# Top-k search state in one-column values, and VectorE products that read one operand from PSUM

**Trace summary.** The page is one execution under the profiler, slowest core; times in us unless marked ns, Lnnn a source line. Parts: engine busy times, 40 slices in busy tenths (PEclk is TensorE's granted clock), DMA queues, the critical chain, the costliest instruction groups (busy, mean ns, idle before and its releaser), DMA issues. The chain is left out here.

```text
span 1283.4 us, 23412 instructions; the slowest of 8 cores (1258.2 to 1283.4 us)
## 1 busy us (share of the span) xinstructions
PE 1184.3 (92%) x8722; PEld 1136.8 (89%) x8722; DVE 917.8 (72%) x1518; ACT 578.7 (45%) x1044; POOL 840.5 (65%) x594
## 2 busy tenths in 40 slices
PE   2989999999999999999999997997977998689998
PEld 1889999999999999999999996876865778689997
DVE  4976675677768877777777768389988546976675
ACT  4544444444444534444444455331234545356662
POOL 1588877899986699999989954410233204449972
PEclk9988888999999999999999997998767788889999
DMA  7222212222223122222222222120132018447772
GB/s 216 84 99 99 95 71 99 71 98 101 100 101 126 67 100 99 99 100 99 99 100 100 97 70 67 36 82 33 50 104 99 33 49 267 145 164 263 262 260 87
DMA packets 22497, 140.91 MB, mean 110 GB/s; under 512 B 3070, under 2 KB 4430, under 8 KB 7282
## 3 DMA queue, kind: packets, MB, share of 16 engines
q1 hardware_dynamic: 22386, 139.43, 31.3%
HBM read 137.55 MB, written 1.65 MB: 108 GB/s over the span
## 5 line engine op out<-in xcount | busy, mean ns | idle before, releaser
L569 POOL TENSOR_TENSOR f1w_lo<-f1raw,f1w_hi 128x512 fp32r<-128x512 f32 x224 | 321.9, 1437 | 70.5 <-ACT f1w_hi L471 54.8
L306 PE MATMUL f1ps<-f1xs_lo,f1w_hi 128*128 128x260 f32 x1248 | 360.6, 289 | 8.0 <-DVE f1xs_lo L301 4.5
L308 PE MATMUL f1ps<-f1xs_hi,f1w_hi 128*128 128x260 f32 x1248 | 359.5, 288 | 0.0
L307 PE MATMUL f1ps<-f1xs_hi,f1w_lo 128*128 128x260 f32 x1248 | 359.2, 288 | 0.0
L1175 POOL TENSOR_TENSOR w_lo<-raw,w_hi 128x1024 fp32r<-128x1024 f32 (+2 forms) x77 | 195.5, 2550 | 242.6 <-ACT w_hi L1539 242.3
L569 POOL TENSOR_TENSOR f1w_lo<-f1ts,f1w_hi 128x512 fp32r<-128x512 f32 x160 | 230.5, 1441 | 59.4 <-ACT f1w_hi L471 49.6
L306 PEld LDWEIGHTS f1ps<-f1xs_lo,f1w_hi 128*128 128x128 f32 x1248 | 243.5, 195 | 10.5 <-issue 3.9
L308 PEld LDWEIGHTS f1ps<-f1xs_hi,f1w_hi 128*128 128x128 f32 x1248 | 243.9, 195 | 0.0
L307 PEld LDWEIGHTS f1ps<-f1xs_hi,f1w_lo 128*128 128x128 f32 x1248 | 243.8, 195 | 0.0
L306 PE MATMUL f1ps<-f1h_lo,f1w_hi 128*128 128x260 f32 x704 | 203.8, 289 | 6.2 <-DVE xT L643 6.2
L307 PE MATMUL f1ps<-f1h_hi,f1w_lo 128*128 128x260 f32 x704 | 202.8, 288 | 0.0
(11 more groups left out here) (337 smaller groups left out, 2211.3 us busy)
## 6 DMA issues: line engine op xcount, KB each, us to landing
raw<-in_w_stream SPq DMA_DIRECT2D x48, 1024.0 KB, 5.9
f1raw<-in_w_up SPq DMA_DIRECT2D x44, 1024.0 KB, 5.3
f1raw<-in_w_down SPq DMA_DIRECT2D x22, 1024.0 KB, 5.2
raw<-in_w_down SPq DMA_DIRECT2D x8, 896.0 KB, 5.5
xT<-in_x SPq DMA_DIRECT2D x8, 520.0 KB, 10.2
raw<-in_w_down SPq DMA_DIRECT2D x4, 1024.0 KB, 6.2
out_y<-x_own SPq DMA_DIRECT2D x4, 144.0 KB
out_kv<-kvT SPq DMA_DIRECT2D x1, 520.0 KB
```

The lines of the kernel that those rows point to most:

```text
L306: nc.tensor.matmul(out, w_hi, x_lo, start=first, stop=False)
L307: nc.tensor.matmul(out, w_lo, x_hi, start=False, stop=False)
L308: return nc.tensor.matmul(out, w_hi, x_hi, start=False, stop=final)
L569: nc.gpsimd.tensor_tensor(slot(w_lo, j), source(j), slot(w_hi, j).bitcast(F32), ALU.subtract)\
```

**Timings so far.**

- three runs, median: 1271.27 us (1270.85 to 1298.77)
- profiled execution, span of the slowest core: 1283.4 us (the eight cores: 1258.2 to 1283.4)
- TensorE matmul busy: 1184.3 us (92%)
- VectorE busy: 917.8 us (72%)
- GpSimd busy: 840.5 us (65%)
- ScalarE busy: 578.7 us (45%)

**Reference program.**

```python
def dsa_attend(q, q_idx, w_idx, t_pos, k, v, k_idx, top_k):
    L = k.shape[1]
    s_pos = jnp.arange(L, dtype=jnp.int32)
    rel = jax.nn.relu(jnp.einsum('bqhd,bsd->bqhs', q_idx, k_idx))
    score = jnp.einsum('bqhs,bqh->bqs', rel, w_idx).astype(jnp.float32) * IDX_SCALE
    adm = (s_pos[None, :] // CHUNK) <= (t_pos[:, None] // CHUNK)
    score = jnp.where(adm[None], score, -jnp.inf)
    _, sel = lax.top_k(score, top_k)
    ...

def mix_output(attn, hm, mo, g_a, g_b, g_mnorm, w_ba, w_bb, w_out):
    ...
    hm = hm.reshape(B, T, H * dv).astype(mo.dtype) * g_mnorm * jax.nn.sigmoid(mo)
    y = jax.nn.sigmoid(g_a) * (attn @ w_ba) + jax.nn.sigmoid(g_b) * (hm @ w_bb)
    return y @ w_out
```

**Patch.** The state of the search (sign, candidate, count) was handled in two-column tiles, one column for the prompt rows and one for the sample rows, with three dependent steps after each count: keep, key, candidate. Now each column is handled by an operation of its own, the limits are constants in the instruction, and the candidate is updated directly: the candidate with its bit flipped is prepared beside the count, and what depends on the count is one comparison and one combination. Outside the search, the read-outs of the gate, output, up and down tiles go to PSUM banks that are not in use, and the products and sums read one operand there; the scaling of aq reads PSUM too. In the FFN, Silu writes its result to SBUF. The root of the last norms goes to PSUM as well.

```diff
@@ -999,8 +999,9 @@
         tops, prev, prev_c, row_d = M.low("tops", [1, 3, ROWS]), M.low("prev", [1, ROWS]), M.low("prev_c", [ROWS, 1]), \
             M.low("row_d", [ROWS, 2 * NT])
         Gt, dec, gws = M.low("Gt", [P, 4, ROWS]), M.low("dec", [P, 2, NT]), M.low("gws", [P, 2, HM])
-        neg, neg_top, key, cand, keep = (M.low("sel_" + n, [P, 2], I32) for n in ("neg", "neg_top", "key", "cand", "keep"))
-        cnt, need, want = (M.low("sel_" + n, [P, 2]) for n in ("cnt", "need", "want"))
+        neg, neg_low, cand, flipped, lose = (M.low("sel_" + n, [P, 2], I32) for n in
+                                             ("neg", "neg_low", "cand", "flipped", "lose"))
+        cnt, need = (M.low("sel_" + n, [P, 2]) for n in ("cnt", "need"))
         nm, sm, inv = (M.low("att_" + n, [P, HA + 1]) for n in ("nm", "sm", "inv"))
         den, iv, ss, rs, sc = (M.low("ml_" + n, [P, 2, HM]) for n in ("den", "iv", "ss", "rs", "sc"))
         root_mark = M.low("root_mark", [1, 2])
@@ -1008,7 +1009,7 @@
 
         rows_at = xT_at + FT * 2 * NO * 4
         ya, yb = (M.at(n, [P, 2, NO], rows_at + j * 2 * NO * 4) for j, n in enumerate(("ya", "yb")))
-        r1, r2, r3 = (M.at(n, [P, NO], rows_at + (4 + j) * NO * 4) for j, n in enumerate(("r1", "r2", "r3")))
+        r1, r2 = (M.at(n, [P, NO], rows_at + (4 + j) * NO * 4) for j, n in enumerate(("r1", "r2")))
         row_mask, row_dead = row_c[:, 0:P], row_c[:, P:2 * P]
         pick = row_c[:, 2 * P:2 * P + 2 * HM * P].rearrange("r (n p) -> r n p", p=P)
         dec_at = 2 * P + 2 * HM * P
@@ -1016,6 +1017,7 @@
         ps = psum(nc, mem, "m_ps", [P, 8, 512])
         ps_m = ps[:, 2:8].rearrange("p (s b) n -> p s (b n)", b=2)
         rms = [ps[:, 2, 0:HALF], ps[:, 3, 0:HALF], ps[:, 4, 0:NO]]
+        ya_p, yb_p, r3 = ps[:, 4:6, 0:NO], ps[:, 3, 0:NO], ps[:, 3, NO:2 * NO]
         ps_sums = ps[:, 5, 0:NT]
 
         w_in = early_in + [sem(f"w_in{n}") for n in range(2, 4)]
@@ -1085,8 +1087,8 @@
             return {"index": lambda: (ikw, kvT)[i][:, OWN], "mk": lambda: mk[:, i, OWN],
                     "mv": lambda: mv[:, 2 * x + i, OWN], "iq": lambda: iq[:, i], "mq": lambda: mq[:, i],
                     "aq": lambda: aq[:, 2 * x + i], "og": lambda: og[:, 2 * x + i],
-                    "sig": lambda: sig[:, 2 * x + i], "up": lambda: (ya, yb)[i][:, x % 2],
-                    "out": lambda: ya[:, i], "down": lambda: ya[:, i]}[kind]()
+                    "sig": lambda: sig[:, 2 * x + i], "up": lambda: yb_p if i else ya_p[:, x % 2],
+                    "out": lambda: ya_p[:, i], "down": lambda: ya_p[:, i]}[kind]()
 
         def norm_parts(c, k):
             if c == 2:
@@ -1571,7 +1573,7 @@
                     if kind == "branch":
                         n = 2 * x + i
                         act.wait_ge(y_ok, n + 1)
-                        s_.activation(y_hl[:, n, 0:NO], ya[:, n % 2], ACT.Copy).then_inc(yh_ok, 1)
+                        s_.activation(y_hl[:, n, 0:NO], ya_p[:, n % 2], ACT.Copy).then_inc(yh_ok, 1)
                     if (kind, x, i) in (("out", 0, 0), ("down", 0, 0)):
 
                         n = int(kind == "down")
@@ -1580,7 +1582,7 @@
                         square(0, 2 * x + i)
                     if kind == "up" and i == 0:
                         own_done(act, p, 0)
-                        s_.activation(ya[:, x % 2], ya[:, x % 2], ACT.Silu).then_inc(silu_ok, 1)
+                        s_.activation(ya[:, x % 2], ya_p[:, x % 2], ACT.Silu).then_inc(silu_ok, 1)
                     if kind == "down" and x % 3 == 2:
                         square(1, 2 * (x // 3) + i)
 
@@ -1714,7 +1716,7 @@
 
                 def sums(o, x):
                     act.wait_ge(rin_ok, x + 1)
-                    s_.activation(r3[:], r2[:], ACT.Sqrt).then_inc(rt_ok, 1)
+                    s_.activation(r3, r2[:], ACT.Sqrt).then_inc(rt_ok, 1)
                     if x == 0:
                         for k in range(KT):
                             act.wait_ge(x2f_ok, k + 1)
@@ -1800,7 +1802,7 @@
 
                 def y_rest(n):
                     dve.wait_ge(yh_ok, n + 1)
-                    v.tensor_tensor(y_hl[:, n, NO:], ya[:, n % 2], y_hl[:, n, 0:NO].bitcast(F32), ALU.subtract)\
+                    v.tensor_tensor(y_hl[:, n, NO:], ya_p[:, n % 2], y_hl[:, n, 0:NO].bitcast(F32), ALU.subtract)\
                         .then_inc(yl_ok, 1)
 
                 def tile(p, i):
@@ -1820,41 +1822,48 @@
                     if kind == "up" and x >= 2:
 
                         dve.wait_ge(hidl_ok, x - 1)
+                    if kind == "up" and i and x:
+                        dve.wait_ge(hid_ok, x)
                     dve.wait_ge(seg_ok, s + 1)
-                    own_sum(dest(p, i), s)
                     if kind == "aq":
                         n = 2 * x + i
-                        own_done(dve, p, i)
+                        bank = ps[:, SEGS[s].bank]
+                        chain(v.tensor_reduce(bank[:, 2 * NO:3 * NO], bank[:, 0:2 * NO].rearrange("p (a n) -> p n a", a=2),
+                                              AX_X, ALU.add))
+                        chain.wait()
                         dve.wait_ge(c_mid, 16 * 3)
-                        v.tensor_scalar(aq[:, n], aq[:, n], qscale[:, n:n + 1], None, ALU.mult).then_inc(aq_ok, 1)
+                        v.tensor_scalar(aq[:, n], bank[:, 2 * NO:3 * NO], qscale[:, n:n + 1], None, ALU.mult).then_inc(ev_v, 1)
+                        return
+                    own_sum(dest(p, i), s)
                     if kind == "out":
                         n = 2 * x + i
                         own_done(dve, p, i)
-                        v.tensor_tensor(x_own[:, n], x_own[:, n], ya[:, i], ALU.add).then_inc(x_ok, 1)
+                        v.tensor_tensor(x_own[:, n], x_own[:, n], ya_p[:, i], ALU.add).then_inc(x_ok, 1)
                     if kind == "up" and i == 1:
                         own_done(dve, p, 1)
                         dve.wait_ge(silu_ok, x + 1)
-                        v.tensor_tensor(yb[:, x % 2], ya[:, x % 2], yb[:, x % 2], ALU.mult).then_inc(hid_ok, 1)
+                        v.tensor_tensor(yb[:, x % 2], ya[:, x % 2], yb_p, ALU.mult).then_inc(hid_ok, 1)
                     if kind == "down":
                         n = 2 * (x // 3) + i
                         own_done(dve, p, i)
-                        v.scalar_tensor_tensor(x_own[:, n], ya[:, i], 0.5, x_own[:, n], ALU.mult, ALU.add).then_inc(x_ok, 1)
+                        v.scalar_tensor_tensor(x_own[:, n], ya_p[:, i], 0.5, x_own[:, n], ALU.mult, ALU.add).then_inc(x_ok, 1)
 
                 def branch(p, x, i):
                     n = 2 * x + i
                     a, b = SEG_OF[p, i]
                     if n >= 2:
                         dve.wait_ge(yl_ok, n - 1)
-                    for dst, s in ((ya, a), (yb, b)):
+                    chain.wait()
+                    for dst, s in ((ya_p[:, n % 2], a), (yb_p, b)):
                         dve.wait_ge(seg_ok, s + 1)
-                        own_sum(dst[:, n % 2], s)
+                        own_sum(dst, s)
                     own_done(dve, p, i)
 
                     dve.wait_ge(sg_ok, 2)
-                    chain(v.tensor_tensor(ya[:, n % 2], ya[:, n % 2], sig[:, n], ALU.mult))
-                    chain(v.tensor_tensor(yb[:, n % 2], yb[:, n % 2], sig[:, KT + n], ALU.mult))
+                    chain(v.tensor_tensor(ya_p[:, n % 2], ya_p[:, n % 2], sig[:, n], ALU.mult))
+                    chain(v.tensor_tensor(yb[:, n % 2], yb_p, sig[:, KT + n], ALU.mult))
                     chain.wait()
-                    v.tensor_tensor(ya[:, n % 2], ya[:, n % 2], yb[:, n % 2], ALU.add).then_inc(y_ok, 1)
+                    v.tensor_tensor(ya_p[:, n % 2], ya_p[:, n % 2], yb[:, n % 2], ALU.add).then_inc(y_ok, 1)
                     if n:
                         y_rest(n - 1)
                     if n == KT - 1:
@@ -1907,45 +1916,49 @@
 
                 VIEWS = ((P, S[:], SEQ), (DEC_SEQ, Ss[:], LS))
                 TOPS = ((P, tops_p[:], SEQ), (DEC_SEQ, tops_s[:], LS))
+                WANT = (TOPK, TOPK_S)
                 steps = [0]
 
                 def counted(j, limit, op=ALU.is_ge, views=VIEWS):
                     n, view, cols = views[j]
                     found = hits if views is VIEWS else hits_16
-                    chain(v.tensor_scalar(found[0:n, j * SEQ:j * SEQ + cols], view, limit if isinstance(limit, float) else limit[0:n], None,
-                                          op, ALU.add, accum_out=cnt[0:n, j:j + 1]))
-
-                def select_begin():
-
-                    chain(v.memset(want[:, 0:1], float(TOPK)))
-                    chain(v.memset(want[:, 1:2], float(TOPK_S)))
-                    chain.wait()
+                    chain(v.tensor_scalar(found[0:n, j * SEQ:j * SEQ + cols], view, limit, None, op, ALU.add,
+                                          accum_out=cnt[0:n, j:j + 1]))
+
+                def select_begin(js=(0, 1)):
+
```

(59 more changed lines are left out.)

**Forecast.** The prediction took VectorE, with stalls inside its instructions, to set the end of most of the search, and TensorE to fill the second FFN; 12 + 7 + 1 = 20 us off 1271.3 gave 1251 us, 80% range 1240 to 1262 us.

**Outcome.** The edit saved 2.8% of the run time.

The changed kernel is faster: the ratio of its time to that of the kernel before is 0.9722, with a 95% interval of 0.9676 to 0.9767. On the 1271.27 us of before that is 1271.27 x 0.9722 = 1235.9 us, 35.3 us less. The profiled execution took 1236.2 us, and its eight cores lie between 1223.4 and 1234.3 us. (Executions in which one die ran at a lower clock are left out of the ratio on both sides.)

What follows compares the result with a forecast made beforehand.

Steps and rivals of the forecast that it cites:

- one-column values would not meet the stalls: Search, small VectorE operations: one-column values and constant thresholds should avoid stalls of 15 us, plus 2 us for the keep update.
- PSUM operands would lose theirs: Branch stage, two gate products over eight tiles: with one operand in PSUM, 12 us of stalls were expected to go.
- The strongest way to no gain: Search: one-column tensor_scalar still stalls, six operations per count, extra ones eat the branch gain; time ends near 1275 us.
- 0.1 us more per count, 3 to 4 us in all: Search: estimated cost of six small operations per count in place of three, in a shorter chain.
- of the net 17 us I count 12, since TensorE is nearly full too: Search: 15 us of key and candidate stalls plus 2 us for keep, with 12 us counted as gain.
- the discount for TensorE: Search: only 12 of 17 us counted, as TensorE was busy 116 of 144 us at clock 0.80.
- I count 7 us of the 12: Branch stage, gate products: 7 of 12 us of stalls gained, since VectorE's following two-operand SBUF split would wait instead.
- I had allowed 5: Gates: the part of the 12 us of stalls not counted as gain, for waits passed to VectorE's own split.
- 1 us for the residual sums: Residual sums before the second FFN: 1 us of gain counted.
- its products bring nothing: Second FFN, 1140 to 1275 us: no gain from its products, as TensorE is busy 134.9 of 135 us.
- 12 + 7 + 1 = 20 us: Whole kernel: search, gate products and residual sums together take 20 us off 1271.3, to about 1251 us.

**Why the prediction was right in its mechanism and too small in its size.**

The main cause of the gain: before, short VectorE instructions that read two SBUF tensors, and the scaling of aq, which reads one of 144 columns, waited inside themselves for up to 2.4 us until a GpSimd weight split ended, while VectorE was what set the end of the search and of the gate stage. The change gives these instructions one column or an operand in PSUM, and then they don't wait. Shown by taking away the other side: with GpSimd's splits cut to 4 of 256 columns in the kernel before, every key update takes 0.16 us where its longest took 2.38, every gate product 0.31 us, and the stage of gates and output projection takes 34.4 us in place of 49.0, as it does with the change (34.5).

**The waits and their cure.** I predicted that one-column values would not meet the stalls and that PSUM operands would lose theirs. Both held: in three kinds of one-column steps, 184 uses in all, none is more than 7 ns above the median of its kind, and the first gate product takes 316 to 317 ns. The strongest way to no gain, one-column steps that still wait, did not come. The Trainium skill, in "SBUF — State Buffer", section "SBUF: two separate sides", says that the SBUF ports which VectorE and GpSimd share go as an exclusive lock to whichever starts first, for its whole instruction, when the VectorE instruction has two SBUF inputs or runs in a mode that uses both of its ports. The trace agrees: with the new steps in two-column tiles the flip and the comparison took 1.92 and 2.26 us across two splits, and 0.15 and 0.16 us where GpSimd was idle.

**The price of the one-column form.** I estimated 0.1 us more per count, 3 to 4 us in all. A count without a wait takes 2.73 us against 2.58, which is 0.15 x 31 = 4.7 us. So this term was nearly right, and it says that the shorter chain of two dependent steps is no gain by itself here: twice as many instructions eat it. In two columns the same chain takes 2.47 us per count, but keeps the waits, and its search span was 139.3 us against 129.0 with one column.

**The first step that failed: "of the net 17 us I count 12, since TensorE is nearly full too".** The search became 17.6 us shorter, and that this is near 17 is luck. The 17 us were the stalls of the key and candidate updates (15) and of the keep update (2), not yet net: less my own 3 to 4 us for the new form they are 13 to 14. And the stalls were more than I had counted. These are VectorE's groups in the search of the kernel before (busy us, mean ns, then idle before); the last two I had not looked at:

```profile
L1948 DVE SCALAR_TENSOR_TENSOR sel_key<-sel_keep,sel_key 128x2 int32<-128x2 int32 x31 | 13.6, 438 | 1.1
L1940 DVE SCALAR_TENSOR_TENSOR sel_cand<-sel_key,sel_neg 128x2 int32<-128x2 int32 x16 | 9.2, 578 | 0.2
L1946 DVE TENSOR_TENSOR sel_keep<-sel_cnt,sel_want 128x2 int32<-128x2 f32 x31 | 7.0, 226 | 1.1
L1829 DVE TENSOR_SCALAR aq<-aq,qscale_sb 128x144 f32<-128x144 f32 x4 | 3.1, 764 | 0.1
L1960 DVE TENSOR_TENSOR sel_cand<-sel_key,sel_neg 128x2 int32<-128x2 int32 x1 | 2.3, 2287 | 0.0
```

At 0.16 us each, and 0.30 for aq, their stalls are 8.6 + 6.7 + 2.0 + 1.9 + 2.1 = 21.3 us. The one-column form cost 4.7 us, and 3.5 us of stall came back in the tie-breaking (last section), which leaves about 13 us; VectorE's busy time in the stretch did fall by 12.1 us, from 130.0 to 117.9. The other 5.5 us are pauses, 14.2 before and 8.7 after. So the discount for TensorE was wrong in its sign: TensorE was busy 116 of 144 us at a granted clock of 0.80, and it did not hold the search back but gave VectorE pauses that went away with the stalls. Before, VectorE had paused 4.4 us for TensorE, in five read-outs of aq, og and mv (the waits of VectorE in the search of the kernel before: us in total, times, longest us):

```profile
DVE rows L1992 <- ACT row_e L1612: 3.3, 1, 3.3
DVE aq L1798 <- PE m_ps L1293: 2.0, 2, 1.5
DVE og L1798 <- PE m_ps L1293: 1.8, 2, 1.5
DVE row_d L2030 <- ACT row_gw L1616: 1.7, 1, 1.7
DVE mv L1798 <- PE m_ps L1293: 0.6, 1, 0.6
```

After the change only the two waits for ScalarE (3.3 and 1.7 us) are left. The clock does not explain it: with the search's new form alone, two cores at 0.84 had no pause for TensorE, and before, two cores at 0.87 and 0.88 had 3.9 and 3.5 us. That a VectorE held up by stalls lets TensorE run dry and then waits for it in turn fits this, but no run shows it by itself. TensorE's limit does come into play once still more stalls are gone: in the kernel before with GpSimd's splits cut short, the four cores at 0.84 and 0.85 paused 1.2 to 2.6 us for TensorE and had search spans of 118.7 to 120.4 us, the four at 0.97 did not pause and had 116.5.

**The second: "I count 7 us of the 12" in the gates, since the split that VectorE does itself would wait instead.** By the first gate product, the first residual sum and the reciprocal on the profiled cores, the gates fell from 29.7 to 18.7 us (1088.4 to 1118.1 before, 1055.0 to 1073.7 after), by 11.0. The wait was passed on, but little of it. These are VectorE's four splits in the gate stage after the change, from its timeline:

```profile
1057.61 0.86 DVE L1796 TENSOR_TENSOR w_lo<-raw,w_hi 128x512 fp32r<-128x512 f32 x1
...
1062.23 1.60 DVE L1796 TENSOR_TENSOR w_lo<-raw,w_hi 128x512 fp32r<-128x512 f32 x1
...
1067.57 0.68 DVE L1796 TENSOR_TENSOR w_lo<-raw,w_hi 128x512 fp32r<-128x512 f32 x1
...
1072.46 0.68 DVE L1796 TENSOR_TENSOR w_lo<-raw,w_hi 128x512 fp32r<-128x512 f32 x1
```

At 0.68 us each without a wait they lose 0.18 + 0.92 = 1.1 us together, where I had allowed 5 (before the change they took 0.68 to 0.69 us, so none waited). There is one such split per pair of tiles, where the gate products had been four chances per pair to meet GpSimd.

**The third: "1 us for the residual sums".** From the first residual sum to the reciprocal it was 19.3 us before and 15.8 after, 3.5 us less. My 1 us had no row behind it. This is their group before:

```profile
L1833 DVE TENSOR_TENSOR x_own<-x_own,ya 128x144 f32<-128x144 f32 x8 | 9.8, 1220 | 0.3
```

At 0.30 us each, as after the change, 7.4 us of this were stalls, the longest sum taking 2.42 us. Only about half of it came off, and here a second limit did show: VectorE now waits 4.8 us for TensorE in this stretch, against 1.7 before. The splits behind the sums take 1.22 us before and after.

**The second FFN.** I said that its products bring nothing, as TensorE is busy throughout. The SwiGLU product went from a longest use of 667 ns to 305 ns, and the stage from 140.0 to 138.9 us on the profiled cores. Over eight cores the medians are 140.0 us before and 139.0 with the change, but the cores overlap (139.4 to 140.2 and 138.9 to 139.9), so it brought 1 us at most.

**The sum.** Predicted 12 + 7 + 1 = 20 us; measured 17.6 + 11.0 + 3.5 + 1.0 = 33.1 us, and 35.3 us by the ratio. The time by the ratio, 1235.9 us, lies 4 us below the range's lower end of 1240, and faster by over 2% had been given 0.33, within 2% 0.64. The misses in the sum have one sign: in the search and the gates I discounted measured stalls for a second limit whose size I had not measured, and the stalls of the residual sums, the aq scaling and the last candidate update I had not read. What is left between 33.1 and 35.3, about 2 us, stays open. The attention stage was 6.5 us shorter in the profile after (medians 99.6 and 93.1), with granted clocks of 0.90 to 0.98 there against 0.81 to 0.89. With the search's new form alone it was 97.6 us and with the PSUM operands alone 101.6. The clock goes with differences of this size: in that last run the core at 0.93 took 94.7 us there and the three at 0.76 to 0.78 took 104.1 to 105.3. No run holds the clock fixed, so how much of the 6.5 us is the change's stays open.

**What to carry to other kernels.**

Where GpSimd and VectorE both work on SBUF, look at the spread between the shortest and the longest use of one line: a 0.16 us instruction with a longest use of 2.4 us is a wait in disguise, and busy time counts it as work. If VectorE sets the end of that stage, a spare PSUM bank for one operand, or one-column values with constants in the instruction, took such waits away in full.

How much of the stalls reaches the time differs by stage: of 12 us in the gate products 11.0 came off; of 7.4 us in the residual sums 3.5, as VectorE then waited for TensorE; of 21.3 us in the search 17.6, with 4.7 us of price and 3.5 us of returned stall against it and 5.5 us of pauses for it. So list every instruction of the stage that reads SBUF and has a spread, price the new form, and keep the three apart. Don't judge a rewrite by its dependent steps alone: the same steps cost 0.26 us more per count in one-column form than in two columns (2.73 against 2.47 us), and the search still wins 10 us by it.

**What the runs showed that I had not expected.**

- A single-tensor operation waits too when it has two columns: the flip (128x2, from one SBUF tensor with a constant) took up to 2,280 ns, while in one column its 60 uses lay between 129 and 138 ns. Before the change the scaling of aq, also one SBUF tensor, had shown it at 144 columns: 294 ns at its shortest, 2,169 at its longest. Many columns alone do not make the wait, though: the counts over 1,024 columns, one SBUF tensor and a one-column limit, took 1,278 to 1,280 ns in all 17 uses before.
- Waits are left in the changed kernel. With GpSimd's splits cut short, two operations on the gate rows of the mLSTM take 0.29 and 0.42 us; in the changed kernel, as before it, they take 2.3 and 2.5 us (groups of core 0, busy us, mean ns, idle before):

```profile
L2013 DVE TENSOR_TENSOR_SCAN row_mx<-row_x 36x128 f32<-36x128 f32 x1 | 2.5, 2472 | 0.0
L2011 DVE TENSOR_TENSOR row_x<-rows,row_b 36x128 f32<-36x128 f32 x1 | 2.3, 2308 | 0.0
```

- Part of the stalls taken away in the search came back at its end. Ties are broken by a scan and a combination of SBUF tensors; before, they took 2.28 and 1.28 us, with GpSimd idle. After the change the earlier search lets them fall under three splits in a row (VectorE, then GpSimd), and they take 3.5 us more:

```profile
947.05 3.91 DVE L1979 TENSOR_TENSOR_SCAN rel<-rel 128x1024 f32<-128x1024 f32 x1
...
951.06 3.12 DVE L1982 SCALAR_TENSOR_TENSOR rel<-rel,sel_need 128x1024 f32<-128x1024 f32 x1
```

```profile
943.67 9.43 POOL L1177 TENSOR_TENSOR w_lo<-raw,w_hi 128x1024 fp32r<-128x1024 f32 x3
```

The search span of 117.6 us without most of GpSimd's splits, against 129.0 us with the change, bounds what is still to be had there, less the price of the new form, which that kernel does not pay.
